# A decoder block with mixture of experts on one core: ScalarE's order of squares and bank copies in the first stage

## The diff under test

ScalarE takes the squares of tiles 0 to 5 first. Then it copies the banks of tiles 0 and 1, does the square of tile 6, copies tile 2, does the square of tile 7, and copies tiles 3 to 7. No instruction is added or dropped, and no other engine's program changes.

```diff
-            for t in range(NT):
+            def x_squares(t):
                 a.wait_ge(x_in[0 if t < 4 else t // 2 - 1], 16)
                 link(a.activation(SQ[:, :], XI[t % 6], ACT.Square, accum_out=st[:, t:t + 1]))
                 a.nop().then_inc(h_ssq, 1)
+
+            for t in range(6):
+                x_squares(t)
             for t in range(NT):
+                if t in (2, 3):
+                    x_squares(t + 4)
                 for s in range(2):
                     a.wait_ge(h_tps, 2 * t + s + 1)
                     a.activation(hT[:, 4 * s:4 * s + 4, t * P:(t + 1) * P],
```

## What the kernel has to compute

```python
def rms_norm(x, g):
    xf = x.astype(jnp.float32)
    y = xf * lax.rsqrt(jnp.mean(xf * xf, axis=-1, keepdims=True) + NORM_EPS)
    return (y * g.astype(jnp.float32)).astype(x.dtype)

mod = (c_act @ w_ada[l] + b_ada[l]).reshape(B, 6, D)[:, :, None, :]
shift1, scale1, gate1, shift2, scale2, gate2 = (mod[:, i] for i in range(6))
h = rms_norm(x, g_pre_mix[l]) * (1.0 + scale1) + shift1
proj = h @ w_in            # first matmul on h: needs h transposed
```

## Where the time went without the edit

| what | value |
|---|---|
| median of 3 runs | 2604.68 us (2603.52 to 2609.58) |
| the profiled execution | 2598.47 us, span 2596.9 us |
| TensorE, VectorE, ScalarE busy | 94%, 85%, 72% of the span |
| mean granted TensorE clock | 0.976 of full speed |
| scale and shift of one row tile on VectorE (L1525, L1526) | 1.28 us and 1.22 us |
| eight transposes of a tile (L715) | 1.10 us at the first tile, 1.97 us at the second |
| first projection group (L778) | starts at 68.70 us, 128 matmuls in 55.20 us |
| issue of the load of tiles 6 and 7 | 45.28 us |

### Its profile

One profiled execution on the slowest core, in us unless ns is written; L12 is line 12 of the kernel. 1 busy time (PEld: TensorE's weight loads), 2 busy tenths in 40 slices (PEclk: granted clock), 3 DMA queues, 4 the chain that ended last, 5 costly groups with the idle time before them and its releaser, 6 DMA issues.

```text
span 2596.9 us, 36766 instructions
## 1 busy us (share of the span) xinstructions
PE 2434.3 (94%) x11506; PEld 1884.6 (73%) x11506; DVE 2196.1 (85%) x2475; ACT 1858.8 (72%) x2286; POOL 304.4 (12%) x475
## 2 busy tenths in 40 slices
PE   2999888899799999999999999999999999999977
PEld 1467755655577888888888888888888888877762
DVE  6634557846788999999999999999999999988966
ACT  2123434712488898888888998888889888888861
POOL 3000032700200000000000000000000000000006
PEclk8999988999799999999999999999999999999998
DMA  8613310041699774807961978002993667999978
GB/s 306 251 50 130 161 52 16 13 159 65 250 395 394 272 281 153 323 32 253 396 251 70 346 259 315 32 32 73 366 395 127 234 242 282 395 394 397 397 282 304
DMA packets 231200, 593.72 MB, mean 229 GB/s; under 512 B 12961, under 2 KB 14285, under 8 KB 227949
## 3 DMA queue, kind: packets, MB, share of 16 engines
q1 hardware_dynamic: 211568, 521.80, 53.6%
q0 software_dynamic: 19584, 71.31, 7.3%
HBM read 536.43 MB, written 56.64 MB: 228 GB/s over the span
## 4 chain that ended last, share of the span: by engine, by line
PE 58%; DMA 9%; DVE 8%; issue 5%; SPq 2%; ACT 2%; POOL 2%; DVEq 0%; ACTq 0%; POOLq 0%
PE PS L1033 49%; DMA R<-in_b_gate_up_dram 8%; PE PS L997 4%; PE PS L715 3%; DVE Q L1807 2%; SPq L455 2%; POOL W L708 1%; ACT Q L1355 1%; DVE am L1664 1%; DVE W L1658 1%; PE PS L847 1%; PE PS L976 1%; ACT Q L1366 1%; DVE more_ring L1807 0%; SPq L463 0%
## 5 line engine op out<-in xcount | busy, mean ns | idle before, releaser
L1033 PE MATMUL PS<-Q 128*128 128x512 f32 x4992 | 1202.4, 393 | 3.0 <-DVE Q L1807 1.2
L1033 PEld LDWEIGHTS PS<-Q 128*128 128x128 f32 x4992 | 924.8, 188 | 195.4 <-issue 5.9
L1807 DVE TENSOR_TENSOR Q<-W,Q 128x1024 fp32r<-128x1024 f32 x832 | 978.1, 1219 | 43.0 <-ACT Q L1355 37.8
L1355 ACT ACTIVATE Q<-W 128x1024 fp32r<-128x1024 f32 x828 | 832.8, 1049 | 15.8 <-PE PS L1033 13.7
L1033 PE MATMUL PS<-more_ring,Q 128*128 128x512 f32 x2496 | 601.6, 390 | 10.2 <-DVE Q L1824 10.2
L1033 PEld LDWEIGHTS PS<-more_ring,Q 128*128 128x128 f32 x2496 | 467.4, 188 | 112.7 <-DVE more_ring L1807 14.9
L1807 DVE TENSOR_TENSOR more_ring<-W,more_ring 128x1024 fp32r<-128x1024 f32 x416 | 498.0, 1220 | 2.7 <-ACT more_ring L1355 2.3
L1355 ACT ACTIVATE more_ring<-W 128x1024 fp32r<-128x1024 f32 x416 | 432.7, 1056 | 61.8 <-PE PS L1033 59.3
L801 PE MATMUL PS<-Q 128*128 128x512 f32 (+1 forms) x768 | 164.3, 375 | 16.6 <-DVE Q L1532 9.0
L715 PE MATMUL PS<-ident,R 128*128 128x128 f32 x960 | 140.5, 283 | 31.2 <-DVE R L1836 10.9
L801 PEld LDWEIGHTS PS<-Q 128*128 128x128 f32 x768 | 136.0, 196 | 46.2 <-issue 12.8
(11 more groups left out here) (261 smaller groups left out, 1888.0 us busy)
## 6 DMA issues: line engine op xcount, KB each, us to landing
W<-in_w_gate_up_dram SPq DMA_DIRECT2D x256, 1024.0 KB, 13.9
W<-in_w_down_dram SPq DMA_DIRECT2D x64, 2048.0 KB, 14.5
R<-in_b_gate_up_dram SPq DMA_DIRECT2D x64, 512.0 KB, 13.2
expert_rows<-R POOLq DMA_DIRECT2D x52, 512.0 KB, 7.0
W<-in_w_ada_dram SPq DMA_DIRECT2D x24, 1024.0 KB, 7.1
expert_rows<-W SPq DMA_DIRECT2D x4, 4096.0 KB, 29.6
W<-in_w_in_dram SPq DMA_DIRECT2D x4, 2048.0 KB, 8.9
W<-in_x_dram SPq DMA_DIRECT2D x3, 2048.0 KB, 12.8
```

The costliest lines, as they stand in the source:

```text
L1033: m = pe.matmul(PS[:, 2 * h + a, :], rows[:, k, :], piece[place(s)][:, a * 512:(a + 1) * 512], start=(h == 2 and k == 0 and step == 0), st ...
L1355: a.activation(hi[place(s)], raw[:, s % NS, :], ACT.Copy).then_inc(hi_done, 1 + skip)
L1807: v.tensor_tensor(lo[place(s)], raw[:, s % NS, :], hi[place(s)].bitcast(F32), ALU.subtract).then_inc(lo_done, 1 + skip)
```

## Forecast, written ahead of the run

The prediction took the changed stage to be bound by a wait, then by VectorE: 2604.68 us less 5.9 for the stall is 2598.8, and some 1 us back for the clock gave 2599.6 us, range 2595.5 to 2603.5.

## Measured

The edit hardly moved the run time (-0.37%).

| | before | after |
|---|---|---|
| median, first job (6 executions each) | 2604.07 us (2603.52 to 2609.58) | 2593.93 us (2591.36 to 2594.81) |
| ratio of the times | | 0.9963, interval 0.9953 to 0.9973 |
| the profiled execution | 2598.47 us, span 2596.9 us | 2594.50 us, span 2592.9 us |

A job is one set of timed executions whose times are compared with each other. The kernel became faster, by 10.1 us in this job, and the interval of the ratio is a gain of 7.0 to 12.2 us of 2604.07. The spans of the two profiled executions are only 4.0 us apart.

The account below looks back on a forecast made before the run.

Parts of the forecast that it names:

- The size of the stall: First stage: VectorE's whole 5.98 us wait ahead of tile 4 goes, 5.9 us taken off; projection starts near 62.8 us.
- the sums of tiles 6 and 7: First stage: square 6 still at 50.34 us, square 7 near 52.7, both sums ready before VectorE reaches tiles 6 and 7.
- The deduction for the clock: Start of the first projection: its first microseconds may run at half speed, some 1 us lost in the mean.
- The prediction's own sum: Whole kernel: 2604.68 - 5.9 = 2598.8 us, then some 1 us for the clock, given as 2599.6 us.
- The range about the base: Whole kernel: 2595.5 to 2603.5 us about a forecast of 2599.6, starting from 2604.68 us before.
- The chance of more than 0.3%: Whole kernel: chance 0.12 of faster by over 0.3%, against 0.84 for within 0.3%.
- The feared way to a slower kernel: Clock low for some 15 us of projection and again later: 14 us lost, 2613 us; slower by over 0.3%: 0.04.

## Afterwards

### Why the prediction was right in the mechanism and wrong in the time

**What the change did.** In the kernel before, ScalarE had finished six squares at 44.35 us and then stood 5.99 us in front of the seventh, waiting for its rows; the copies of the first two row tiles, transposed by 43.95 and 47.28 us, were behind it in ScalarE's program. TensorE found no free banks and VectorE no free buffer, and VectorE stood for 5.98 us. With the copies put ahead, VectorE goes from tile to tile without that idle time, and the first projection starts 5.9 us earlier. That is the main cause of the measured gain. From the start of the projection to the start of the second projection group TensorE is busy for all but 0.8 of 77.6 us in both kernels, and what follows takes as long as before (2450.6 and 2452.8 us in two traces before; 2452.4, 2450.0 and 2450.9 us in three after), so those microseconds stay won to the end. Three runs bear it out. With the copies of tile 0 alone put early, VectorE's stall fell from 5.98 to 3.58 us and the kernel was 2.6 us faster (0.3 to 4.9). With seven extra squares ahead of the first copies, 3.84 us of the stall came back and 1.45 us were lost to a lower clock in the projection; the kernel was 1.0 us faster, which is none within the error (1.6 slower to 3.4 faster). With six extra squares ahead of the last two copies alone, VectorE's work stayed early and only the projection came 5.1 us later, with 2.54 us lost to the clock on top; the ratio was 0.9999. In the last two runs the late start and the clock were not taken apart.

**ScalarE's program order.** The Trainium skill, "TensorE: Matmul & The Clock Gate", section "Architectural detail", says that ScalarE's queue is strictly first in, first out. The traces agree: the banks of tile 0 had been full since 43.95 us, and ScalarE began to copy them at 52.87, behind both late squares.

**The size of the stall: right.** The prediction took off 5.9 us for VectorE's wait of 5.98 us and said that the projection would start near 62.8 us. It started at 62.85, 63.03 and 63.27 in three traces. That the place agrees so closely is in part luck, since all that lies ahead shifts from one execution to the next: in a second trace of the kernel before the projection started at 70.28 us instead of 68.70. The difference is not luck: counted from VectorE's first scale, the projection starts after 28.45 and 27.69 us before, and after 21.62, 22.45 and 22.47 us in the changed kernel, 5.9 us sooner in the mean. It also said that the sums of tiles 6 and 7 would be ready in time. They were, with 0.8 us to spare for the last one. That margin was thinner than the squares' own times say, because GpSimd's two small operations on the sum took 0.82 and 1.47 us beside busy VectorE, and 0.19 and 0.56 us when it was free.

**The deduction for the clock: wrong here, but the risk was real.** The prediction gave back 1 us because the projection might begin at half clock. In all three traces of the change the first 4 us of the projection had a granted clock of 1.00, and the group took 55.20 us as before. That the first microseconds can be slow was shown by two other runs. Where TensorE had been idle for 6.45 us ahead of the projection, it began at a clock of 0.50 and the group took 57.74 us, 2.54 us more. With seven extra squares ahead of the first copies it began at 0.63, though the transposes ran right up to it, and the group took 56.65 us, 1.45 us more. So the 1 us was of the right size for a slow start, which the traces of the change did not have; what decides between the two after such transposes stays open. The same page of the Trainium skill, section "What's actually happening", names a throttled clock of 1.2 GHz as the default, which activity releases; the trace with the idle TensorE agrees, with 0.50 of full speed in its first 4 us. The start at 0.63 right behind transposes shows that their activity did not always release it. The prediction's own sum also has a slip: 2598.8 and 1 are 2599.8, not 2599.6; it changes nothing.

**The range about the base: too narrow, and this decided.** The prediction subtracted from a median of three executions, 2604.68 us, and gave 4 us to either side. The measured 2593.93 us lie 5.7 us below its 2599.6, in rounded parts: 0.6 us because the base came out at 2604.07, 0.8 us because of the deduction for the clock, and 4.2 us because the job showed 10.1 us of gain where the stall accounts for 5.9. For such a rest the prediction had no term. The profiled execution of the same program had taken 2598.47 us, and the three themselves lay between 2603.52 and 2609.58: a spread of 11 us stood on the page and was not used. In one later job 44 executions of the kernel before lay between 2596.79 and 2609.19 us, and the longer ones were those with a lower mean granted clock (2608.2 us at 0.973, 2597.8 us at 0.977). In two later jobs the changed kernel's median was 2595.02 and 2597.38 us, and its gains were 7.5 us (4.4 to 10.7) and 4.9 us (2.6 to 7.3), against 9.6 us by the ratio (7.0 to 12.2) in the first. Weighted together it is 7.1 us, with 1.5 us either way. So the first job's 10.1 us probably hold some 3 us that the change did not bring, and no trace shows a gain behind the first projection.

Where those 3 us come from stays open. The draw of clocks is one candidate: the six executions of the change in the first job had clocks of 0.976 to 0.978 throughout, those of the later jobs 0.973 to 0.978. It doesn't account for everything: at a mean clock of 0.977 the changed kernel took 2593.9, 2592.7 and 2596.5 us in the three jobs (means of 2, 2 and 5 executions). Nor are the clocks of the two kernels to be compared as they stand, since the change shortens a stretch with a low clock: from VectorE's first scale to the projection it is 28.45 and 27.69 us at 0.64 and 0.57 before, 21.62, 22.45 and 22.47 us at 0.68, 0.62 and 0.70 after. That alone raises the mean over the kernel by an estimated 0.0014. No run sets the clock. A range for one job should have been some 3 us wider to the lower side.

**The chance of more than 0.3%: too low.** 5.9 us are 0.23%, and 7.1 us are 0.27%, both short of 0.3%; but with such a scatter one job can well show 0.37%, as the first of three did. 0.12 was little for it. The feared way to a slower kernel, a clock that stays low for 15 us, is in none of the eight traces: even after 6.45 us of idle TensorE the granted clock of the projection was 0.86 in the second 4 us.

### What to carry to other kernels

On an engine that runs in order, look at what stands behind an instruction that waits for a load: if it is work whose inputs are ready and whose result frees a buffer of another engine, it belongs ahead. The gain is read from the stall of the engine that feeds the next busy stretch (VectorE's 5.98 us here), not from the idle time of the engine that is reordered, though that was 5.99 us here. With the copies of tile 0 alone put early, ScalarE's wait for the rows was still 4.93 us, while VectorE's stall had fallen by 2.4 us and the time by 2.6. And the gain stays only if the busy stretch behind has no other limit. And before an effect of 0.2% is put in numbers, the spread of the executions belongs in the range: here it was 12 us for an effect of 6.

### What the runs showed of the hardware

- The granted clock at the start of a long group of matmuls differed with what TensorE did before. Idle for 6.45 us before it: 0.50 in the first 4 us, then 0.86, and the group took 57.74 us. Eight transposes in every 2.46 us up to the start: 1.00 in six traces, and the group took 55.20 us in each. But the seventh such trace began at 0.63 and took 56.65 us. It had gaps of 1.00 and 1.36 us between the transposes some microseconds earlier; the kernel before had gaps of 1.02 and 1.36 us and began at 1.00. Why that one and not the others, no run tells.
- The granted clock went up and down under one steady pattern. With the same eight transposes in every 2.46 us the first trace of the change had 0.50 from 45 to 50 us, 0.93 from 50 to 54, 0.50 from 54 to 60, and 0.95 from 60 to 64, where the projection began at 62.85.
- The time of one unchanged program followed its mean granted clock: 10.4 us from 0.973 to 0.977, some 2.6 us for every 0.001. That is as much as 0.001 of 2600 us; the executions show the two together, not which causes which. The two traces of the kernel before show the differences spread over the run: 2.34 us before the changed stage, 1.9 us in the second projection and what follows it, 2.9 us in the experts, and 2.6 us the other way in the last stage.
- GpSimd's operation of one column took 0.56 us alone and 1.47 to 1.53 us while VectorE ran its scales and shifts back to back. The Trainium skill, "SBUF — State Buffer", section "SBUF: two separate sides", says that the two engines share a port pair which one of them locks for a whole instruction, and that this holds for a VectorE operation with two SBUF inputs against a GpSimd operation that reads SBUF. The lengths agree with waiting out what is left of one VectorE operation of 1.22 or 1.28 us, though no run took that apart.
